# Low parts of the norms and of the mixing moved between VectorE and GpSimd

**Trace summary.** The page is one execution under the profiler, slowest core; times in us unless marked ns, Lnnn a source line. Parts: engine busy times, 40 slices in busy tenths (PEclk is TensorE's granted clock), DMA queues, the critical chain, the costliest instruction groups (busy, mean ns, idle before and its releaser), DMA issues.

```text
span 873.8 us, 16525 instructions
## 1 busy us (share of the span) xinstructions
PE 843.5 (97%) x5984; PEld 788.8 (90%) x5984; DVE 652.3 (75%) x1158; ACT 555.2 (64%) x1009; POOL 228.7 (26%) x252
## 2 busy tenths in 40 slices
PE   4999999999999999999999999999999999999996
PEld 3998989999998999999888889999998888888885
DVE  6989999895779898787766858847589866556552
ACT  5777979986746676666555586466646666555441
POOL 2258633331322053333111100010022142222111
PEclk9999999999999999999999999999999999999999
DMA  5756464444566466555547444445346466555741
GB/s 207 222 189 199 144 188 143 132 138 125 165 194 192 122 199 203 180 186 178 197 168 218 140 170 143 121 122 169 117 140 185 146 211 191 178 188 168 225 135 49
DMA packets 42304, 146.11 MB, mean 167 GB/s; under 512 B 4704, under 2 KB 7024, under 8 KB 42224
## 3 DMA queue, kind: packets, MB, share of 16 engines
q1 hardware_dynamic: 41472, 143.67, 52.6%
q10 hardware_dynamic: 752, 1.39, 0.5%
HBM read 144.00 MB, written 1.05 MB: 166 GB/s over the span
## 4 chain that ended last, share of the span: by engine, by line
PE 82%; DVE 11%; issue 4%; ACT 3%; DMA 1%; POOL 0%; DVEq 0%; ACTq 0%
PE px L518 20%; PE px L522 14%; PE px L523 13%; PE px L524 13%; PE px L519 10%; DVE wlo L1327 4%; DVE px L1381 2%; PE px L561 1%; PE px L583 1%; PE px L528 1%; PE px L529 1%; PE px L530 1%; PE px L718 1%; DVE hx L1344 1%; PE px L584 1%
## 5 line engine op out<-in xcount | busy, mean ns | idle before, releaser
L1327 DVE TENSOR_TENSOR wlo<-raw,whi 128x1024 fp32r<-128x1024 f32 x267 | 334.3, 1259 | 28.6 <-ACT whi L857 28.5
L857 ACT ACTIVATE whi<-raw 128x1024 fp32r<-128x1024 f32 x267 | 280.1, 1052 | 59.4 <-PE px L519 29.1
L522 PE MATMUL px<-hx,whi 128*128 128x256 f32 x1072 | 310.9, 290 | 4.8 <-DVE hx L1344 3.1
L523 PE MATMUL px<-hx,whi 128*128 128x256 f32 x1072 | 304.1, 284 | 0.0
L524 PE MATMUL px<-hx,wlo 128*128 128x256 f32 x1072 | 304.0, 284 | 0.0
L522 PEld LDWEIGHTS px<-hx,whi 128*128 128x128 f32 x1072 | 206.1, 192 | 8.0 <-DVE hx L1344 4.2
L523 PEld LDWEIGHTS px<-hx,whi 128*128 128x128 f32 x1072 | 206.5, 193 | 0.4
L524 PEld LDWEIGHTS px<-hx,wlo 128*128 128x128 f32 x1072 | 206.3, 192 | 0.0
L518 PE MATMUL px<-fx,whi 128*128 128x512 f32 x330 | 115.6, 393 | 0.0
L518 PE MATMUL px<-hx,whi 128*128 128x512 f32 x320 | 113.4, 399 | 0.8 <-DVE wlo L1327 0.5
L1892 POOL TENSOR_TENSOR CA<-CA,ct 128x256 f32<-128x256 f32 x90 | 79.2, 880 | 112.5 <-ACT ct L924 56.3
(11 more groups left out here) (298 smaller groups left out, 1286.7 us busy)
## 6 DMA issues: line engine op xcount, KB each, us to landing
raw<-ws SPq DMA_DIRECT2D x267, 512.0 KB, 3.6
tb<-tabs SPq DMA_DIRECT2D x16, 128.0 KB, 2.3
out<-X SPq DMA_DIRECT2D x4, 256.0 KB, 2.5
X<-xs SPq DMA_DIRECT2D x1, 512.0 KB, 4.9
X<-xs ACTq DMA_DIRECT2D x1, 512.0 KB, 5.0
vc<-vecs ACTq DMA_DIRECT2D x1, 320.0 KB, 6.8
msk<-lmask ACTq DMA_DIRECT2D x1, 256.0 KB, 2.8
ug<-pos ACTq DMA_DIRECT2D x1, 128.0 KB, 3.9
```

The costliest lines, as they stand in the source:

```text
L522: e.matmul(b[:, 0:S], H, xh, start=first, stop=False)
L523: e.matmul(b[:, 0:S], H, xl, start=False, stop=False)
L857: e.activation(whi[:, n % NSL, :], raw[:, n % NRAW, :], ACT.Copy).then_inc(s_hi, 1)
L1327: e.tensor_tensor(wlo[:, n % NSL, :], raw[:, n % NRAW, :], whi[:, n % NSL, :], ALU.subtract).then_inc(s_lo, 1)
```

**Starting point.**

| | us |
|---|---|
| median of three runs (lowest, highest) | 875.62 (875.22, 877.06) |
| the profiled execution, its own time | 875.62 |
| its span | 873.8 |
| TensorE matmul busy | 843.5 (97%) |
| VectorE busy | 652.3 (75%) |
| ScalarE busy | 555.2 (64%) |
| GpSimd busy | 228.7 (26%) |

**Computes.**

```python
def rms_norm(x, g):
    return x * lax.rsqrt(jnp.mean(x * x, axis=-1, keepdims=True) + EPS) * g

# first block
z = rms_norm(x, norm1_g) @ w_in                    # "n1": gate, value, q, k, v, mixing gates
...                                                # convolution -> y_a, attention -> y_b
x = x + (sigmoid(g_a) * y_a + sigmoid(g_b) * y_b) @ w_out          # first mixing
h = rms_norm(x, norm2_g)                           # "n2"
x = x + (silu(conv(h @ w_up)[gate]) * conv(h @ w_up)[val]) @ w_down

# second block
z = rms_norm(x, ln_mix) @ w_in_2                   # "mix": c_q, c_kv, k_rope, ...
q = rms_norm(c_q, norm_cq) @ w_uq                  # "cq": rank 384
kv = rms_norm(c_kv, norm_ckv) @ w_ukv              # "ckv": rank 256
...                                                # latent attention -> y_a, gated linear attention -> y_b
x = x + (sigmoid(gate_a) * y_a + sigmoid(gate_b) * y_b) @ w_out_2  # second mixing
u = rms_norm(x, ln_ffn)                            # "ffn"
x = x + (silu(u @ w_gate) * (u @ w_up)) @ w_down
return rms_norm(x, final_norm)
```

**Modification.** In every norm the odd low tiles go to GpSimd and the even ones stay on VectorE, with a semaphore for each engine. In both mixings GpSimd makes all eight low parts. In the feed-forward and in "mix" the weight lows of the first jobs come ahead of the loop of low tiles on VectorE, and rows 1 to 3 are read from PSUM behind it. On TensorE the sum of "cq" comes ahead of the job kr, and that of "ckv" ahead of gq.

```diff
 def normed(inst):
     def ready(k):
-        e.wait_ge(s_nlo, FROM["nlo"][inst] + k + 1)
+        if k % 2:
+            e.wait_ge(s_nlg, FROM["nlg"][inst] + k // 2 + 1)
+        else:
+            e.wait_ge(s_nlv, FROM["nlv"][inst] + k // 2 + 1)

 # TensorE
             job(("ckv", 1), HX, normed("mix"))
+            sums("cq")
             job(("kr", 0), HX)
-            sums("cq")
+            sums("ckv")
             job(("gq", 0), HX)
-            sums("ckv")

 # VectorE
 def low_tile(inst, i, to):
-    e.wait_ge(s_nhi, FROM["nhi"][inst] + i + 1)
-    e.tensor_tensor(to[:, i, 1, :], sq[...], to[:, i, 0, :], ALU.subtract).then_inc(s_nlo, 1)
+    if i % 2 == 0:
+        e.wait_ge(s_nhi, FROM["nhi"][inst] + i + 1)
+        e.tensor_tensor(to[:, i, 1, :], sq[...], to[:, i, 0, :], ALU.subtract).then_inc(s_nlv, 1)

 # both mixings, VectorE
-                if i > MIX_G:
-                    mix_low(0, i - 1, GA, ax[:, i - 1, 1, :], ax[:, i - 1, 0, :])
-            mix_low(0, KD - 1, GA, ax[:, KD - 1, 1, :], ax[:, KD - 1, 0, :])

 # feed-forward, VectorE: plain(n) is now the first part of row(n)
-                for n in range(2):
+                for n in range(4):
                     beside(keys[n])
-                    for i in (range(4), range(4, NSQ))[n]:
-                        scaled(inst, i, X[:, i, :], g)
-                    plain(n)
-                plain(2)
+                    if n == 0:
+                        for i in range(4):
+                            scaled(inst, i, X[:, i, :], g)
+                        row(0)
+                    elif n == 1:
+                        for i in range(4, NSQ):
+                            scaled(inst, i, X[:, i, :], g)
                 for i in range(KD):
                     e.wait_ge(s_mm, BLOCKS[keys[3], i])
                     low_tile(inst, i, hx)
                     if i + NSQ < KD:
                         scaled(inst, i + NSQ, X[:, i + NSQ, :], g)
-                beside(keys[2])
-                plain(3)
-                beside(keys[3])
-                if f == 0:
-                    for n in range(4):
-                        row(n)
+                for n in range(1, 4):
+                    row(n)

 # "mix", VectorE: the weight lows of ckv 0 go ahead of the low tiles
-            for n, key in enumerate(FIRST[:3]):
+            for n, key in enumerate(FIRST):
                 beside(key)
...
-            beside(FIRST[3])

 # GpSimd
+def low_tiles(inst, to, behind=None):
+    for i in range(1, NORMS[inst][0], 2):
+        e.wait_ge(s_nhi, FROM["nhi"][inst] + i + 1)
+        if behind:
+            e.wait_ge(s_mm, BLOCKS[behind, i])
+        e.tensor_tensor(to[:, i, 1, :], sq[...], to[:, i, 0, :], ALU.subtract).then_inc(s_nlg, 1)
...
+            low_tiles("n1", hx)                  # ahead of the memsets of CI, VT and Q
...
-            for i in range(MIX_G):
+            for i in range(KD):
                 split_low(0, i, GA, ax[:, i, 1, :], ax[:, i, 0, :], ENDS["ao", 7])
...
+                low_tiles(inst, hx, (ku, 1))     # in ffn(f), ahead of product(0)
...
+            low_tiles("mix", hx, ("ckv", 0))
             add_square("cq", 1)
+            low_tiles("cq", cx[:, 0:3, :, :])
+            low_tiles("ckv", cx[:, 3:5, :, :])
...
-            for i in range(MIX_G):
+            for i in range(KD):
                 split_low(1, i, GA2, MX[i][1], MX[i][0], ENDS["go", 7])
```

More of the change, by code:

```diff
@@ L212, in norm_counts @@
              "nt": lambda k, n: n * (k not in ("cs", "fin")), "nhi": lambda k, n: n * (k not in ("cs", "fin")),
-             "nlo": lambda k, n: n * (k not in ("cs", "fin")),
+             "nlv": lambda k, n: (n + 1) // 2 * (k not in ("cs", "fin")),
+             "nlg": lambda k, n: n // 2 * (k not in ("cs", "fin")),
              "xgh": lambda k, n: n * (k in ("n2", "mix", "ffn")), "xgl": lambda k, n: n * (k in ("n2", "mix", "ffn"))}
@@ L251 @@
         {("wo2", i) for i in range(KD)} | {(k, i) for k in ("fg", "fu") for i in range(2, FT)})
-MIX_G = 5
 def two_blocks(nc, ws, x, vecs, pos, w_gate2, tabs, masks, out):
@@ L396, in two_blocks @@
         s_con, s_cst, s_zero = sem("s_con"), sem("s_cst"), sem("s_zero")
-        s_sq, s_add, s_sum, s_rms, s_nt, s_nhi, s_nlo = (sem(n) for n in (
-            "s_sq", "s_add", "s_sum", "s_rms", "s_nt", "s_nhi", "s_nlo"))
+        s_sq, s_add, s_sum, s_rms, s_nt, s_nhi, s_nlv, s_nlg = (sem(n) for n in (
+            "s_sq", "s_add", "s_sum", "s_rms", "s_nt", "s_nhi", "s_nlv", "s_nlg"))
         s_xgh, s_xgl = sem("s_xgh"), sem("s_xgl")
@@ L410, in two_blocks @@
         s_ca, s_ctanh, s_cg, s_chi, s_clo = (sem(n) for n in ("s_ca", "s_ctanh", "s_cg", "s_chi", "s_clo"))
-        s_mix, s_mixh, s_mixl, s_mixv = (
-            [sem(f"{n}{a}") for a in range(2)] for n in ("s_mix", "s_mixh", "s_mixl", "s_mixv"))
+        s_mix, s_mixh, s_mixl = ([sem(f"{n}{a}") for a in range(2)] for n in ("s_mix", "s_mixh", "s_mixl"))
         s_t1, s_t2, s_row = sem("s_t1"), sem("s_t2"), sem("s_row")
@@ L475, in low_done @@
             return (s_flg[f], i + 1) if i < FT - 2 else (s_flv[f], i - FT + 3)
-        def mix_low_done(a, i):
-            return (s_mixl[a], i + 1) if i < MIX_G else (s_mixv[a], i - MIX_G + 1)
         block = st.enter_context(nc.Block())
@@ L645, in mixed @@
                 e.wait_ge(s_mixh[0], k + 1)
-                e.wait_ge(*mix_low_done(0, k))
+                e.wait_ge(s_mixl[0], k + 1)
             for i in range(KD):
@@ L837, in mixed2 @@
                 e.wait_ge(s_mixh[1], k + 1)
-                e.wait_ge(*mix_low_done(1, k))
+                e.wait_ge(s_mixl[1], k + 1)
             for i in range(KD):
@@ L1170, in _ @@
                 if n == 1:
-                    e.wait_ge(s_nlo, FROM["nlo"]["cq"])
+                    e.wait_ge(s_nlv, FROM["nlv"]["cq"])
+                elif n == 2:
+                    e.wait_ge(s_nlg, FROM["nlg"]["cq"])
                 square("cq", n, cc[:, n, :])
@@ L1337, in scaled @@
                 if i >= NSQ:
-                    e.wait_ge(s_nlo, FROM["nlo"][inst] + i - NSQ + 1)
+                    if (i - NSQ) % 2:
+                        e.wait_ge(s_nlg, FROM["nlg"][inst] + (i - NSQ) // 2 + 1)
+                    else:
+                        e.wait_ge(s_nlv, FROM["nlv"][inst] + (i - NSQ) // 2 + 1)
                 e.scalar_tensor_tensor(out=sq[:, nt_slot(inst, i), :], in0=src, scalar=vec(g, i),
@@ L1342, in low_tile @@
             def low_tile(inst, i, to):
-                e.wait_ge(s_nhi, FROM["nhi"][inst] + i + 1)
-                e.tensor_tensor(to[:, i, 1, :], sq[:, nt_slot(inst, i), :], to[:, i, 0, :], ALU.subtract).then_inc(s_nlo, 1)
+                if i % 2 == 0:
+                    e.wait_ge(s_nhi, FROM["nhi"][inst] + i + 1)
+                    e.tensor_tensor(to[:, i, 1, :], sq[:, nt_slot(inst, i), :], to[:, i, 0, :], ALU.subtract).then_inc(
+                        s_nlv, 1)
             def norm(inst, src, g, to):
@@ L1491, in mix @@
                                            op1=ALU.add).then_inc(s_mix[a], 1)
-            def mix_low(a, i, G, to, hi):
-                e.wait_ge(s_mixh[a], i + 1)
-                e.tensor_tensor(to, G[:, i, :], hi, ALU.subtract).then_inc(s_mixv[a], 1)
             for i in range(KD):
@@ L1568, in ffn @@
                 R = rst[:, NORMS[inst][2], 0:S]
[L1570 to L1576, removed]
                 def row(n):
@@ L1583, in row @@
                     if n < 4:
-                        b, done = tt[:, i + 2 * (n % 2), :], s_row
+                        z = buf if f else tt[:, i + 2 * (n % 2), :]
+                        e.wait_ge(s_mm, ENDS[keys[n]])
+                        e.wait_ge(s_rms, FROM["rms"][inst] + 1)
+                        e.tensor_tensor(z, b[:, 0:S], R, ALU.mult).then_inc(done, 1)
+                        if f:
+                            return
+                        b, done = z, s_row
                     elif f:
@@ L1840, in _ @@
                 mix(1, ("mo", i), i, GA2, GB2, ("go", i))
-                if i > MIX_G:
-                    mix_low(1, i - 1, GA2, MX[i - 1][1], MX[i - 1][0])
-            mix_low(1, KD - 1, GA2, MX[KD - 1][1], MX[KD - 1][0])
             for i in range(KD):
@@ L1855, in _ @@
         def _(e):
+            def low_tiles(inst, to, behind=None):
[3 more added lines that the diff above has]
+                        e.wait_ge(s_mm, BLOCKS[behind, i])
+                    e.tensor_tensor(to[:, i, 1, :], sq[:, nt_slot(inst, i), :], to[:, i, 0, :], ALU.subtract).then_inc(
+                        s_nlg, 1)
             def add_square(inst, i):
```

**Outcome.** Slower: a run takes 0.65% more time than it did.

The changed kernel took 881.25 us (median of six runs, 880.07 to 884.3), the kernel before 875.42 on the same chip. The ratio is 1.0065, 95% interval 1.0044 to 1.0087: about 5.7 us slower. The profiled execution took 881.09 us, with a span of 879.3 and a mean granted clock of 0.995 (before: 0.998).

What follows compares the result with a forecast made beforehand. TensorE was taken to bound the kernel, busy 843.5 of 873.8 us. Terms of plus 2.5, plus 0.6, plus 1.2 and minus 0.6 summed to plus 3.7 us, giving 879.3 us, range 876.3 to 882.8.

Steps and rivals of the forecast that it cites:

- direction: Whole kernel: slower by over 0.2%, chance 0.78; within 0.2%, 0.17; faster by over 0.2%, 0.05.
- largest term: Sum of cq's squares, called before kr: TensorE arrives 2.9 us earlier, GpSimd's add perhaps about 1 us; plus 2.5 us.
- strongest way to the other side: At cq the add takes about 1.26 us, the 1.5 us wait disappears, odd tiles stay hidden: 873.8 us; no own chance.
- The mixings: Second mixing: its last low part takes 1.26 instead of 0.42 us on GpSimd; plus 0.6 us.
- The norms: Four eight-tile norms: hand-over with a slower odd tile, mostly hidden by blocks ahead; plus 0.3 us each, 1.2 in all.
- The weight lows ahead: In the norms: earlier weight subtractions save some short waits; minus 0.6 us.

**Why the prediction was right in direction and range, and wrong in its largest term.**

**The main cause.** The kernel lost 5.7 us because TensorE, which bounds it, waits for operands at more places. Two places carry most of it. In the two mixings GpSimd now makes the last low parts, at 1.26 us each against 0.42 on VectorE. This change alone cost 2.5 us (ratio 1.0028, 1.0013 to 1.0042; medians 878.92 and 875.88), and putting only it back took the changed kernel from 1.0065 to 1.0033 of before. In the trace of the changed kernel the two mixings cost 0.73 and 1.09 us. In the first feed-forward VectorE now makes two weight lows, 2.35 us, ahead of the normalised tiles that TensorE needs next, and half of these tiles are GpSimd's: 1.7 us in the two traces of both together in which TensorE kept its full clock there, 1.4 of it by the order alone and 0.3 by GpSimd's tiles alone.

**A part of it is clock.** Over its 25 recorded runs the mean granted clock of the changed kernel is 0.9940 on average; over 61 runs of the kernel before, in three groups, it is 0.9961 to 0.9966. Among runs of one kernel, a mean clock lower by 0.001 went with 0.65 us more (164 runs of eleven kernels, each compared with its own group). By this estimate about 1.5 of the 5.7 us, and 0.8 of the 2.5 us of the mixings alone, goes with time at the lower of TensorE's two levels (1.2 and 2.4 GHz), beside the waits themselves. It is a relation among runs; no run isolates it.

**Why the parts look cheaper alone.** VectorE's order alone made no difference (ratio 0.9994), and GpSimd's tiles in the norms alone made none that could be measured (1.0008). Each of them removes the same old wait of 1.45 us, at the sum of cq's squares, and with it pays for what it costs elsewhere. Together they can remove it only once: the stretch around it gained 1.69 us with the order alone, 0.75 with the tiles alone (they also bring a wait of 1.08 us for a low tile there), and 0.74 with both when the sum was left in its old place. So 1.7 us of gains do not add up. The single effects (-0.5, +0.7 and +2.5 us, from the ratios), this 1.7 and 0.55 for the moved sum make 4.95 us, inside the measured 3.9 to 7.6; but each single effect is known only to within about 1.3 us, so the sum is a rough one.

**The step that failed: the sum of cq.** The prediction gave its largest term, 2.5 of 3.7 us, to this place: TensorE would arrive 2.9 us earlier, and GpSimd's add, 4.12 us long before and now behind four low tiles, would end only about 1 us sooner. The add took 0.74 us and TensorE's wait fell from 1.45 to 0.33 us. The whole stretch around it came out 0.19 us ahead, although it also holds the hand-over of "mix", where the wait for a low tile grew from 0.31 to 1.08 us. With the sum back in its old place the kernel still took 881.05 us. The mechanism was not idle: where the sum was early but the low tiles stayed on VectorE, the add took 1.85 us and the wait was 2.06. What was wrong was to take the length of an add that had been held up as the length it would have elsewhere. The prediction did name a short add, as its strongest way to the other side, but by weight lows moved off it; the add was short with weight lows beside it. (The 873.8 us given for that way do not follow from what it names: 875.62 less a wait of 1.5 us is 874.1.)

**The mixings: right place, too small.** The prediction put 0.6 us on the last low part of the second mixing. TensorE waits there for the last two, because GpSimd makes them one behind the other, and the stretch cost 1.09 us. The first mixing, which it left out of the sum, cost another 0.73.

**The norms: a term of half the size.** The prediction put 0.3 us on each of four hand-overs, 1.2 in all. In the kernel that had only GpSimd's tiles they cost 0.48 us in n1, 0.30 in the first feed-forward, 0.78 at "mix" (ahead of the sum of cq) and 0.87 in the second feed-forward, 2.4 in all. That these tiles are mostly hidden by the blocks ahead held only for the first feed-forward with the old order.

**The weight lows ahead: wrong sign where it matters.** The prediction gave 0.6 us back for waits on weight lows that would vanish. In the second feed-forward the order gives 0.75 back. In the first one it costs 1.43, because the weight lows stand in front of the tiles that TensorE waits for sooner.

The total, 879.3 us, came near the measured 881.25, and the range held it; but that is in part luck, as an overrated term at cq and underrated ones at the mixings, the norms and the first feed-forward cancelled. The forecast of the direction rested on what held: TensorE has no slack, and GpSimd is the slower engine at the hand-over.

What stays open: with all low parts back and only the new orders left, the kernel took 879.77 us (1.0056), although its trace ends just 1.69 us behind. With VectorE's order alone it lost nothing; what the early sum adds to it was 2.3 us in that stretch (0.60 behind against 1.69 ahead). About 2 us of that measurement are not accounted for, unless by the clock: those five runs have 0.9940 on average against 0.9966 for the kernel before beside them, 1.7 us by the estimate above. Nor do two others fit: with VectorE's order put back the ratio was 1.0030, with the sum put back as well, on another chip, 1.0058, though in the traces the old place of the sum gains 0.55 us. And the 0.78 us between the product of gv and the linear attention is unexplained; that stretch cost between -0.52 and 1.29 us in the other traces, in no order that follows the edits.

**What to carry to other kernels.**

Where one engine bounds a kernel, count the last operand of each hand-over and not the busy share of the engine that makes it: the engine for the last tile is the one that delivers it first, and bulk work such as weight preparation goes behind the tiles that are needed next. Look at each place by itself: the same order that cost 1.43 us in the first feed-forward won 0.75 in the second. The Trainium skill (Perfetto Trace Analysis, Optimizing Scalar/DVE Operations) says that moving operations between VectorE and GpSimd may not help, since they share a read port of SBUF. The 2.5 us that the mixings alone lost agree that it did not help; that the port is the reason there is not shown. When parts of a change are tried one by one, look for a wait that several of them remove, because it is won only once.

**What the runs showed of the hardware that was not expected.**

GpSimd's add of 128 x 256 had three lengths, with the same start, 0.05 or 0.06 us ahead of a weight low on VectorE: 4.12 and 4.11 us beside three weight lows in a row (3.49 us), 1.85 to 1.87 beside weight lows with a pause between them, and 0.73 to 0.74 in all six profiled kernels in which GpSimd had made low tiles just before. In these the weight lows were the ones held up: two took 2.90 us instead of 2.35. The Trainium skill (SBUF — State Buffer, SBUF: two separate sides) says that the two engines share a port pair, which the operation that starts first holds for its whole length while the other blocks. The traces agree that one of the two is held up. That the first to start wins they do not bear out: by the recorded starts the add is first in either case, and yet it is the add that is held up at 4.12 us (the lead of 0.05 us is small, and the profile's times on GpSimd are rough). An add held beside three weight lows in a row also waited longer than for one of them.

TensorE fell to half its clock for about 3 us at a time, at places that differ between the eleven kernels' profiled executions. After the change the granted clock in two neighbouring stretches was

```profile
300.00:302.00 2.00, 0.98 (x4) 0.99 (x5) 2.00 (x4) 0.42 (x1) 1.55 (x2) 0.68 0.75 285
302.00:304.00 2.00, 2.00 (x12) 2.00 (x11) 1.29 (x4) 0.60 (x1) 0.00 (x0) 0.50 0.04 14
```

(stretch, its length, busy us of PE, PEld, DVE, ACT and POOL, granted clock, DMA share, GB/s). The 0.50 is 1.2 of 2.4 GHz. The clock fell at 300.72 us, behind a wait of 0.68 us and 1.1 us into the one of 1.41. Two other kernels with the same two waits kept the full clock there. A wait of 2.1 us at 127 us, which all eleven kernels have, was followed by such a spell in four of them. A spell put TensorE back by 0.9 to 1.6 us by the next mark. At the first feed-forward most of it came back at later waits for weight lows: that stretch cost 1.99 us with it and 1.71 to 1.72 without.

The matmuls of the last feed-forward ran at either of two paces, for the same instructions and a granted clock of 1.00. Matmuls within 100 us, in the kernel before and in that with VectorE's order alone:

```profile
700.00:800.00 100.00, 100.00 (x568) 86.67 (x567) 62.36 (x90) 59.07 (x109) 31.80 (x39) 1.00 0.62 190
```

```profile
700.00:800.00 100.00, 100.00 (x579) 88.14 (x578) 62.45 (x91) 59.08 (x108) 28.03 (x37) 1.00 0.61 192
```

That is 2 us over this loop. Three of eleven profiled executions had the faster pace; the runs do not say what sets it.
